# Opening of a decoder-layer kernel: order of the first loads, place of the norm factors in PSUM, and when the half sums are made

## Chip, cores and metric

The kernel runs on the 8 cores of one Trainium2 chip, as one program. Every core computes the first feed-forward part for all tokens and then its own share of the rest; no core waits for another in the stretch that matters here. The metric is the device time of one execution in microseconds, which is that of the slowest core.

## The reference, cut to what matters

One step of a decoder layer. It begins with a macaron feed-forward half step on all 1032 tokens (1024 of the prompt and 8 new ones behind them), and only this part is touched:

```python
def rmsnorm(x, g):
    y = x * rsqrt(mean(x * x, axis=-1, keepdims=True) + EPS)
    return y * g

def swiglu_ffn(x, g, w_gate, w_up, w_down):
    h = rmsnorm(x, g)
    return (silu(h @ w_gate) * (h @ w_up)) @ w_down

xp = xp + 0.5 * swiglu_ffn(xp, ffn1_norm, ffn1_w_gate, ffn1_w_up, ffn1_w_down)   # D_MODEL 1024, D_FF 2816
```

The mixer, the cross attention, a second feed-forward part and the output norm follow.

## The kernel before, in words

x is kept with its features on the 128 partitions (8 planes `k` of 128 features, `KC` = 8, `KH` = 4) and its 1032 tokens as columns, in four quarters `q` of 258 columns (`QW`). The fp32 products are made of three passes each: every operand is split into a rounded "high" part (by ScalarE) and a rest, the "low" part (by VectorE for x, by GpSimd for weights), and TensorE adds high x high, high x low and low x high. The norm's gain is multiplied into x as it is split; its factor per token (1 over the root of the mean square) is multiplied in later, into the products in PSUM.

D_FF is worked off in chunks of 128. The first two chunks (`c` = 0, 1) are "plain": the gate and the up product of each quarter, in four units `u` (gate planes 0 to 3, gate planes 4 to 7, up 0 to 3, up 4 to 7; each unit and quarter is a group of 12 passes, `plain_products`, L842 to 859). The gate of quarters 0 to 3 lies in PSUM banks 0, 1, 4, 5, the up product in banks 2, 3, 6, 7, each in columns 0 to 257 of 512. The products of chunks 0 and 1 with the down weights follow (`down`), and then Strassen-like groups that need sums of halves of x: S1 to S4, made from the parts A11, A12, A21, A22 of x. Each sum needs a copy times gain (`copies`, ScalarE, L508 to 510; into `op_v`, which shares its place with `op_lo`), a sum (`summed_with`, VectorE, L516; `first_sums` for S1 and S2, `second_sums` for S3), a high (`sum_highs`, ScalarE, L514) and a low (`pool_lows`, GpSimd, L533).

The opening, by engine; each engine works its own list in order, and semaphores tie them:

- SP issues the loads: x tiles 0, 1, 2 (512 KB each), the first gate weights (512 KB, 1024 pieces of 512 bytes), x tiles 3 and 4 together, the first up weights, tile 5, the sample tile 8, tiles 6 and 7.
- TensorE (`opening`, L1687) turns the x tiles by transposes (`x_turned`, two banks of four planes each) in the order 0, 1, 2, 3, 4, 5, 8, 6, 7, with products of units and quarters between them. Behind the products of units 0 and 1 of quarters 2 and 3 it spreads the norm factors over the partitions (`spread`, L577 to 587: per third `tt` of 344 columns, products of a factor column with the identity, into banks 6 and 7 by turns), then come units 2 and 3 of quarters 2 and 3. Since these use banks 6 and 7 too, `bank_free` makes them wait until ScalarE has read out the factors. Chunk 1's first group needs bank 0, which is free when silu 0 is done.
- VectorE copies the turned tiles to x (L2528) and makes the lows (L559). Quarter q can be split once the last tile of its window is there: `X_OF_WINDOW` = (0, 1, 2), (3, 4), (5, 8, 6), (7,).
- ScalarE (`first_opening`, L2275) makes the weights' highs (`plain_high`, L1016), the planes' highs (`high`, L554), the squares of the tiles with their sums (`squares`, L567, in place on `x_in`), the root (L572), the copies of the spread factors to `f_rs` (`root`, L590), the copies for S1 and S3, and then the silus (L1030) and highs (L1034) of chunk 0.
- VectorE's evictions of a plain chunk all stand in line 1178: gate times factor, up times factor, gated, low.
- GpSimd makes the weights' lows (L1346 plain, L1333 down, L1330 later) and lows of the half sums.

Of the kernel before, what the change touches and what calls it, by code (L numbers as in the profile page):

```python
# [23 lines left out]
P = 128  # L24
CORES = 8
D_MODEL = 1024
SEQ = 1024
# [37 lines left out]
NTT = 3  # L65
# [119 lines left out]
def hybrid_layer(nc, a, o):  # L185
    ctx = ExitStack()
    with ctx:
# [283 lines left out]
        class Halves(LateNorm):  # L471
# [68 lines left out]
            def pool_lows(self, pool, name):  # L540
                for j in range(KH):
                    self.sum_low(pool, name, j, self.s_pool_low)
            def quarter_factors(self, q):
                return self.s_rs, self.ot + (1, 2, 3, 3)[q]

        class FirstHalves(Halves):
# [18 lines left out]
            def squares(self, act, i):  # L565
                w = TOK[i][1]
                act.activation(x_in[0:w, i, :], x_in[0:w, i, :], ACT.Square,  # L567
                               accum_out=x_stats[0:w, 0, i:i + 1]).then_inc(self.s_sq, 2 if i < QT else KC)
# [8 lines left out]
            def spread(self, pe, tt):  # L577
                pe.wait_ge(self.s_acc, KC * NTT)
                if tt >= 2:
                    pe.wait_ge(self.s_rs, tt - 1)  # L580
                for i, (c0, w) in enumerate(TOK):
                    lo, hi = max(c0, tt * TT), min(c0 + w, (tt + 1) * TT)
                    if lo < hi:
                        mm = pe.matmul(ps[:, 6 + tt % 2, lo - tt * TT:hi - tt * TT],
                                       x_stats[0:w, 2, i:i + 1].to_broadcast([w, P]), ident[0:w, lo - c0:hi - c0],
                                       start=True, stop=True)
                mm.then_inc(self.s_ms, KC)
            def root(self, act, tt):
                act.wait_ge(self.s_ms, KC * (tt + 1))
                act.activation(self.rs[:, tt, :], ps[:, 6 + tt % 2, 0:TT], ACT.Copy).then_inc(self.s_rs, 1)  # L590
            def recips(self, dve):
                pass
            def bank_free(self, pe, q):
                if q >= 2:
                    pe.wait_ge(self.s_rs, (3, 2)[q - 2])

        class SevenFFN:
# [427 lines left out]
            def act(self, act, opening):  # L1025
# [9 lines left out]
                def plain():  # L1035
                    opening()
                    plain_silus(0)
                    self.plain_high(act, 1, 2)
                    self.plain_high(act, 1, 3)
                    plain_highs(0)  # L1040
                    for name in ("S1", "S2", "S3"):
                        self.norm.sum_highs(act, name)
                    self.down_high(act, 0, 0)
                    plain_silus(1)
                    self.down_high(act, 0, 1)
                    plain_highs(1)
                    self.down_high(act, 0, 2)
                    self.down_high(act, 0, 3)
                    self.norm.sum_highs(act, "S4")
                    self.direct_high(act, 1, 0, self.GATE1)  # L1050
                    self.direct_high(act, 1, 0, self.GATE2)
                    self.sum_high(act, 1, 0, self.W_T3)
# [120 lines left out]
            def dve(self, dve):  # L1173
                def plain_chunk(c):
# [11 lines left out]
                    if c == 0:  # L1186
                        self.norm.first_sums(dve)
# [9 lines left out]
                    if c == 0:  # L1197
                        self.norm.second_sums(dve)
# [346 lines left out]
        def _(sp):  # L1545
            sp.dma_start(ident, a["const"][:, C_IDENT:C_IDENT + P]).then_inc(const_in, 16)
            sp.dma_start(vrows[G_FFN1:G_FFN1 + 8, :], a["ffn1_norm"].rearrange("a (k p) -> (a k) p", p=P)).then_inc(const_in, 16)
            for n, (tiles, landed) in enumerate(X_LOADS):
                i = tiles[0]
                if i == QT:  # L1550
                    sp.dma_start(x_in[0:NS, i, :], a["x_sample"]).then_inc(landed, 16)
                else:
                    sp.dma_start(x_in[:, i:i + len(tiles), :],
                                 a["x_prompt"][0, i * P:(i + len(tiles)) * P, :].rearrange("(t p) d -> p t d", p=P)).then_inc(landed, 16)
                if n == 2:
                    ffn1.gate_load(sp, 0)
                elif n == 3:
                    ffn1.up_load(sp, 0)
# [104 lines left out]
        def _(pe):  # L1663
# [23 lines left out]
            def opening():  # L1687
# [30 lines left out]
                ffn1_n.spread(pe, 0)  # L1718
                pe.wait_ge(gains_in, 3)
                ffn1_n.spread(pe, 1)  # L1720
                ffn1_n.spread(pe, 2)
                for u in (2, 3):
                    for q in (2, 3):
                        if u == 2:
                            ffn1_n.bank_free(pe, q)
                        products(u, q, starts_unit=(q == 2))
# [537 lines left out]
        def _(act):  # L2264
# [7 lines left out]
            act.activation(x_stats[:, 2, 15:16], epsc[:, 0:1], ACT.Copy)  # L2272
            act.wait_ge(gains_in, 1)

            def first_opening():  # L2275
                ffn1.plain_high(act, 0, 0)
                for q in range(4):
                    act.wait_ge(*x_taken(X_OF_WINDOW[q][-1]))
                    for k in range(KC):
                        ffn1_n.high(act, q, k)  # L2280
                        if q == 0 and k == KH - 1:
                            ffn1.plain_high(act, 0, 1)
# [3 lines left out]
                    for i in X_OF_WINDOW[q]:  # L2286
                        ffn1_n.squares(act, i)
                ffn1_n.spread_root(act)
                for tt in range(NTT):
                    ffn1_n.root(act, tt)  # L2290
                ffn1.plain_high(act, 1, 0)
                ffn1.plain_high(act, 1, 1)
                act.wait_ge(xt_done, 2 * (QT + 1) + 2)
                ffn1_n.copies(act, "S1", "A22")
                ffn1_n.copies(act, "S3", "A21")
# [607 lines left out]
```

## Time and profile before

| | |
|---|---|
| time, median of 3 runs | 1133.99 us (1132.43 to 1135.36) |
| profiled execution | 1132.96 us |
| its span on the slowest core, core 6 | 1131.1 us (the eight cores: 1125.2 to 1131.1) |
| busy: TensorE, VectorE, GpSimd, ScalarE | 96%, 52%, 42%, 36% |
| mean granted TensorE clock of the cores | 0.989 to 0.993 of full |
| opening up to the first group of chunk 1, core 6 | 56.4 us |

The profile is one execution, taken on core 6 unless another is named. Times are microseconds from the start of the span. A timeline row gives start, duration, engine, line of the kernel, operation, output and inputs, and in brackets how long the engine had been idle before it and what ended that. Passes of TensorE overlap: a group of n passes takes n steps of about 0.12 us, though each row shows 0.28.

### The profile page before, as it was taken

Reading aid. Unit: us, or ns where it says so; the run is one execution under the profiler, and the core shown is the slowest. Engines: PE = TensorE matmul, PEld = TensorE weight load, DVE = VectorE, ACT = ScalarE, POOL = GpSimd, SP = SyncE. Lnnn points to the kernel's source line nnn. Section 1 sums busy time; section 2 is a strip of 40 time slices with the busy share of each in tenths; the row PEclk is TensorE's granted clock in tenths of the full one; section 3 lists DMA queues with packets and bytes.
Section 4 is the critical chain, followed back from the end, with each engine's and each line's share of the span. In section 5 each row is a group of like instructions: output and inputs, shape, how many; then the busy total and the mean of one; then the engine's idle time right before and its main releaser. Section 6 shows DMA issues by size and latency. Waiting matters only on the chain.

```text
span 1131.1 us, 21325 instructions; the slowest of 8 cores (1125.2 to 1131.1 us)
## 1 busy us (share of the span) xinstructions
PE 1090.9 (96%) x8799; PEld 1056.0 (93%) x8799; DVE 589.9 (52%) x1350; ACT 403.2 (36%) x867; POOL 480.6 (42%) x355
## 2 busy tenths in 40 slices
PE   5899999999999999999999999798999999999997
PEld 5899999999999999999899999798868899899997
DVE  5676453543544445355787886972378821322201
ACT  4852423333343333335333342742643232220001
POOL 2167546686677768768697684001010000000000
PEclk8999999999999999999899999899999999999999
DMA  7011112323332431436433411238066256979960
GB/s 229 24 38 57 57 37 77 85 91 107 103 96 84 122 104 57 141 85 218 151 127 128 166 57 62 73 94 242 23 197 197 78 169 204 285 235 283 299 249 20
DMA packets 132899, 145.59 MB, mean 129 GB/s; under 512 B 4312, under 2 KB 113437, under 8 KB 131522
## 3 DMA queue, kind: packets, MB, share of 16 engines
q1 hardware_dynamic: 132209, 139.42, 40.8%
q0 software_dynamic: 448, 4.72, 1.2%
q8 instruction: 70, 1.15, 0.4%
q14 instruction: 26, 0.21, 0.1%
q10 hardware_dynamic: 146, 0.09, 0.0%
HBM read 127.42 MB, written 15.87 MB: 127 GB/s over the span
## 4 chain that ended last, share of the span: by engine, by line
PE 85%; DVE 5%; ACT 2%; DMA 2%; POOL 1%; issue 1%; DVEq 0%; POOLq 0%; ACTq 0%; SPq 0%
PE ps L899 11%; PE ps L894 11%; PE ps L898 11%; PE ps L2226 7%; PE ps L989 5%; PE ps L993 5%; PE ps L992 5%; PE ps L2106 4%; PE ps L2242 4%; PE ps L1873 3%; PE ps L1869 2%; PE ps L1779 2%; DVE h_lo L466 1%; PE ps L938 1%; PE ps L933 1%; PE ps L937 1%
## 5 line engine op out<-in xcount | busy, mean ns | idle before, releaser
L899 PE MATMUL ps<-op_hi_S,home_lo 128*128 128x258 f32 x640 | 181.1, 283 | 0.0
L894 PE MATMUL ps<-op_hi_S,home_hi 128*128 128x258 f32 x640 | 180.6, 282 | 0.0
L898 PE MATMUL ps<-op_lo_S,home_hi 128*128 128x258 f32 x640 | 180.1, 281 | 0.0
L894 PE MATMUL ps<-op_hi_A,home_hi 128*128 128x258 f32 x480 | 135.7, 283 | 0.4 <-DVE ps L1225 0.4
L899 PE MATMUL ps<-op_hi_A,home_lo 128*128 128x258 f32 x480 | 135.7, 283 | 0.0
L898 PE MATMUL ps<-op_lo_A,home_hi 128*128 128x258 f32 x480 | 135.4, 282 | 0.0
L1225 DVE TENSOR_TENSOR ps<-st_copy,ps 128x258 f32<-128x258 f32 x98 | 40.9, 429 | 165.3 <-PE ps L899 143.8
L894 PEld LDWEIGHTS ps<-op_hi_S,home_hi 128*128 128x128 f32 x640 | 120.8, 189 | 0.0
L898 PEld LDWEIGHTS ps<-op_lo_S,home_hi 128*128 128x128 f32 x640 | 120.7, 189 | 0.0
L899 PEld LDWEIGHTS ps<-op_hi_S,home_lo 128*128 128x128 f32 x640 | 120.6, 188 | 0.0
L1330 POOL TENSOR_TENSOR home_lo<-home_v,home_hi 128x512 fp32r<-128x512 f32 x80 | 106.0, 1337 | 33.7 <-ACT home_hi L1004 32.2
L989 PE MATMUL ps<-g_hi,home_hi 128*128 128x258 f32 x384 | 109.8, 286 | 3.1 <-DVE x_res L1297 2.8
L992 PE MATMUL ps<-g_lo,home_hi 128*128 128x258 f32 x384 | 109.4, 285 | 0.0
L993 PE MATMUL ps<-g_hi,home_lo 128*128 128x258 f32 x384 | 109.3, 285 | 0.0
L1330 POOL TENSOR_TENSOR home_lo<-f_raw,home_hi 128x512 fp32r<-128x512 f32 x60 | 77.6, 1307 | 69.6 <-ACT home_hi L1004 69.6
L1297 DVE SCALAR_TENSOR_TENSOR x_res<-ps,x_res 128x258 f32<-128x258 f32 x224 | 85.1, 417 | 22.6 <-PE ps L993 22.5
L894 PEld LDWEIGHTS ps<-op_hi_A,home_hi 128*128 128x128 f32 x480 | 90.4, 188 | 0.6 <-DVE ps L1225 0.6
L898 PEld LDWEIGHTS ps<-op_lo_A,home_hi 128*128 128x128 f32 x480 | 90.6, 189 | 0.0
L899 PEld LDWEIGHTS ps<-op_hi_A,home_lo 128*128 128x128 f32 x480 | 90.5, 189 | 0.0
L1004 ACT ACTIVATE home_hi<-home_v 128x512 fp32r<-128x512 f32 x80 | 50.5, 631 | 95.1 <-POOL home_v L1341 95.0
L2226 PE MATMUL ps<-hg,ring_b 128*128 128x132 f32 x704 | 79.7, 276 | 0.0
L2226 PEld LDWEIGHTS ps<-hg,ring_b 128*128 128x128 f32 x704 | 79.4, 190 | 0.0
(424 smaller groups left out, 2609.6 us busy)
## 6 DMA issues: line engine op xcount, KB each, us to landing
g_v<-g_keep SPq DMA_DIRECT2D x28, 516.0 KB, 3.5
f_raw<-in_ffn_w_gate SPq DMA_DIRECT2D x22, 512.0 KB, 4.2
f_raw<-in_ffn_w_up SPq DMA_DIRECT2D x22, 512.0 KB, 4.8
ring_b<-in_ffn_w_gate SPq DMA_DIRECT2D x11, 1024.0 KB, 6.4
ring_b<-in_ffn_w_up SPq DMA_DIRECT2D x11, 1024.0 KB, 8.3
ring_b<-in_ffn_w_down SPq DMA_DIRECT2D x11, 1024.0 KB, 6.9
g_keep<-st SPq DMA_DIRECT2D x8, 1290.0 KB, 7.3
f_raw<-in_ffn_w_down SPq DMA_DIRECT2D x14, 512.0 KB, 4.1
```

What stands on the lines that cost most here:

```text
L894: mm = pe.matmul(out, w, xhi[:, k, q], start=self.STARTS[unit] and k == 0, stop=False, skip_group_check=True)
L898: pe.matmul(out, w, xlo[:, k, q], start=False, stop=False, skip_group_check=True)
L899: mm = pe.matmul(out, lo, xhi[:, k, q], start=False, stop=self.STOPS[unit] and k == KH - 1, skip_group_check=True)
L989: mm = pe.matmul(out, whi, xhi, start=(p in self.SPAN_STARTS and i == 0), stop=False, skip_group_check=True)
L992: pe.matmul(out, whi, xlo, start=False, stop=False, skip_group_check=True)
L993: mm = pe.matmul(out, wlo, xhi, start=False, stop=(p in self.SPAN_STOPS and i == 1), skip_group_check=True)
L1004: act.activation(home_hi[h][:, :], src[:, :], ACT.Copy).then_inc(self.high[0], 1)
L1297: dve.scalar_tensor_tensor(out=x, in0=ps[:, self.SPAN_BANKS[j], 0:QW], scalar=0.5, in1=x, op0=ALU.mult, op1=ALU.add).then_inc(self.added, 1)
L1330: pool.tensor_tensor(home_lo[h][:, :], src[:, :], home_hi[h][:, :].bitcast(F32), ALU.subtract).then_inc(self.low[0], 1)
L2106: mm = pe.matmul(ps[:, OUT_BANK[n % OUTS_HELD], 0:W], ring1.slot(unit)[:, c0:c0 + P], src[:, k, :], start=(k == 0), stop=(k == KC - 1))
L2226: mm = pe.matmul(ps[:, bank, 0:W], ring2.slot(unit)[:, c0:c0 + P], hg[:, k, :], start=(k == 0), stop=(k == KC - 1))
L2242: mm = pe.matmul(ps[:, mb, 0:W], ring2.slot(unit)[:, c0:c0 + P], gated[:, c, :], start=(c == 0), stop=(c == FF_CHUNKS - 1))
```

## The change

It touches only the opening:

- SP: the first gate load is issued ahead of x tile 2 instead of behind it.
- ScalarE: its first instruction is a square root instead of a copy. The squares of tiles 0 and 1 come ahead of the gate's highs, and both gate highs ahead of quarter 0's planes; the squares of (2, 3), (4, 5) and (8, 6, 7) come behind the planes of quarters 0, 1 and 2, none behind those of quarter 3. Each square waits for its tile's transposes.
- The spread is one block of 11 products into the free columns of banks 0 to 5; four copies take them out (`factors`), and `bank_free` is gone.
- The copies for S1 and S3 come behind the silus and highs of chunk 0, VectorE's `first_sums` behind its last low. GpSimd's low of S1 waits for the S2 sum, which reads what that low overwrites.

```diff
             def pool_lows(self, pool, name):
                 for j in range(KH):
+                    if name == "S1":
+                        pool.wait_ge(*self.sum_known("S2", j))
                     self.sum_low(pool, name, j, self.s_pool_low)
             def quarter_factors(self, q):
-                return self.s_rs, self.ot + (1, 2, 3, 3)[q]
+                return self.s_rs, (3, 4, 4, 4)[q]
...
             def squares(self, act, i):
                 w = TOK[i][1]
+                act.wait_ge(xt_done, 2 * X_TURNS.index(i) + 3)
...
-            def spread(self, pe, tt):
+            FACTORS = [(i, 384, P, i * P) for i in range(6)] + [(i, 260, 64, 6 * P + 64 * i) for i in range(4)] + [(4, 260, NS, SEQ)]
+            def spread(self, pe):
                 pe.wait_ge(self.s_acc, KC * NTT)
...
+                for bank, col, w, c0 in self.FACTORS:
+                    i, r0 = divmod(c0, P)
+                    rows = TOK[i][1]
+                    mm = pe.matmul(ps[:, bank, col:col + w], x_stats[0:rows, 2, i:i + 1].to_broadcast([rows, P]), ident[0:rows, r0:r0 + w],
+                                   start=True, stop=True)
+                mm.then_inc(self.s_ms, 1)
+            def factors(self, act):
+                act.wait_ge(self.s_ms, 1)
+                rs = self.rs.rearrange("p a b -> p (a b)")
+                for bank, count, col, w, c0 in ((0, 4, 260, 64, 6 * P), (4, 1, 260, NS, SEQ), (0, 3, 384, P, 0), (3, 3, 384, P, 3 * P)):
+                    act.activation(rs[:, c0:c0 + count * w].rearrange("p (i n) -> p i n", i=count), ps[:, bank:bank + count, col:col + w],
+                                   ACT.Copy).then_inc(self.s_rs, 1)
...
                     plain_highs(0)
+                    act.wait_ge(xt_done, 2 * (QT + 1) + 2)
+                    self.norm.copies(act, "S1", "A22")
+                    self.norm.copies(act, "S3", "A21")
...
-                    if c == 0:
-                        self.norm.first_sums(dve)
...
                     if c == 0:
+                        self.norm.first_sums(dve)
                         self.norm.second_sums(dve)
...
-                if n == 2:
+                if n == 1:
                     ffn1.gate_load(sp, 0)
...
-                ffn1_n.spread(pe, 0)
+                ffn1_n.spread(pe)
                 pe.wait_ge(gains_in, 3)
-                ffn1_n.spread(pe, 1)
-                ffn1_n.spread(pe, 2)
                 for u in (2, 3):
                     for q in (2, 3):
-                        if u == 2:
-                            ffn1_n.bank_free(pe, q)
                         products(u, q, starts_unit=(q == 2))
...
-            act.activation(x_stats[:, 2, 15:16], epsc[:, 0:1], ACT.Copy)
+            act.activation(x_stats[:, 2, 15:16], epsc[:, 0:1], ACT.Sqrt)
...
             def first_opening():
+                ffn1_n.squares(act, 0)
+                ffn1_n.squares(act, 1)
                 ffn1.plain_high(act, 0, 0)
+                ffn1.plain_high(act, 0, 1)
                 for q in range(4):
                     act.wait_ge(*x_taken(X_OF_WINDOW[q][-1]))
                     for k in range(KC):
                         ffn1_n.high(act, q, k)
-                        if q == 0 and k == KH - 1:
-                            ffn1.plain_high(act, 0, 1)
                     if q == 0:
                         ffn1.plain_high(act, 0, 2)
                         ffn1.plain_high(act, 0, 3)
-                    for i in X_OF_WINDOW[q]:
+                    for i in ((2, 3), (4, 5), (8, 6, 7), ())[q]:
                         ffn1_n.squares(act, i)
                 ffn1_n.spread_root(act)
-                for tt in range(NTT):
-                    ffn1_n.root(act, tt)
+                ffn1_n.factors(act)
                 ffn1.plain_high(act, 1, 0)
                 ffn1.plain_high(act, 1, 1)
-                act.wait_ge(xt_done, 2 * (QT + 1) + 2)
-                ffn1_n.copies(act, "S1", "A22")
-                ffn1_n.copies(act, "S3", "A21")
```

## Rows read from the trace of the kernel before

**Rows 1.** The page's top: the span, and busy time of each engine.

```profile
span 1131.1 us, 21325 instructions; the slowest of 8 cores (1125.2 to 1131.1 us)
PE 1090.9 (96%) x8799; PEld 1056.0 (93%) x8799; DVE 589.9 (52%) x1350; ACT 403.2 (36%) x867; POOL 480.6 (42%) x355
```

**Rows 2.** Timeline of core 6, TensorE, 0 to 57 us: start, duration, row.

```profile
6.62 4.61 PE L1672 MATMUL ps<-ident,x_in 128*128 128x128 f32 x24 [3.60 <-DMA x_in<-in_x_prompt]
...
17.74 0.55 PE L853 MATMUL ps<-op_hi_A,home_hi 128*128 128x258 f32 x1 [6.52 <-DVE op_lo_A L559]
...
45.25 2.81 PE L584 MATMUL ps<-ident,x_stats 128*128 128x128 f32 x22 [1.00 <-DVE x_stats L576]
48.61 0.39 PE L853 MATMUL ps<-op_hi_A,home_hi 128*128 128x258 f32 x1 [0.55 <-ACT f_rs L590]
...
56.37 0.36 PE L853 MATMUL ps<-op_hi_A,home_hi 128*128 128x258 f32 x1 [1.74 <-ACT f_silu L1030]
```

**Rows 3.** Windows of core 6: PE, PEld, DVE, ACT, POOL busy, granted clock, DMA.

```profile
20.00:25.00 5.00, 5.00 (x29) 5.00 (x29) 4.90 (x8) 4.34 (x9) 2.84 (x2) 0.61 0.73 224
```

**Rows 4.** DMA issues of core 6, issue to landing; last row: SP's timeline.

```profile
x_in<-in_x_prompt SPq DMA_DIRECT2D x1, 512.0 KB, 7.5
...
f_raw<-in_ffn_w_gate SPq DMA_DIRECT2D x1, 512.0 KB, 12.3
...
x_in<-in_x_prompt SPq DMA_DIRECT2D x1, 1024.0 KB, 14.4
...
2.94 0.43 SPq L748 DMA_DIRECT2D f_raw<-in_ffn_w_gate  x1
```

**Rows 5.** Timeline of core 6, VectorE, 0 to 68 us.

```profile
7.77 0.69 DVE L2528 COPY x_res<-ps 128x512 f32<-128x512 f32 x1 [4.47 <-PE ps L1672]
8.62 0.69 DVE L2528 COPY x_res<-ps 128x512 f32<-128x512 f32 x1 [0.16 <-PE ps L1672]
...
25.48 3.30 DVE L559 SCALAR_TENSOR_TENSOR op_lo_A<-x_res,gains,op_hi_A 128x258 fp32r<-128x258 f32 x8 [0.58 <-ACT op_hi_A L554]
...
50.24 6.84 DVE L516 SCALAR_TENSOR_TENSOR op_v_S<-x_res,gains,op_v_S 128x516 f32<-128x516 f32 x8 [0.89 <-ACT op_v_S L510]
...
61.77 5.88 DVE L516 SCALAR_TENSOR_TENSOR op_v_S<-x_res,gains,op_v_S 128x516 f32<-128x516 f32 x4
```

**Rows 6.** Timeline of core 6, ScalarE, 15 to 57 us.

```profile
15.87 1.70 ACT L554 ACTIVATE op_hi_A<-x_res,gains 128x258 fp32r<-128x258 f32 x4
...
42.87 1.28 ACT L572 ACT_TABLE_LOAD   x1
...
46.19 0.46 ACT L590 ACTIVATE f_rs<-ps 128x344 f32<-128x344 f32 x1 [1.72 <-PE ps L584]
...
49.49 5.04 ACT L510 ACTIVATE op_v_S<-x_res,gains 128x516 f32<-128x516 f32 x8
54.55 1.28 ACT L1030 ACT_TABLE_LOAD   x1
55.84 0.66 ACT L1030 ACTIVATE f_silu<-ps 128x258 f32<-128x258 f32 x2
```

**Rows 7.** Groups by line of core 6, ScalarE: count, busy us, mean ns, idle before.

```profile
L567 ACT ACTIVATE x_in<-x_in 128x1024 f32<-128x1024 f32 (+1 forms) x9 | 9.4, 1043 | 0.0
...
L2302 ACT ACT_TABLE_LOAD x1 | 1.3, 1283 | 0.0
```

**Rows 8.** Timeline of core 6, GpSimd, around 62 us.

```profile
61.99 6.82 POOL L533 TENSOR_TENSOR op_lo_S<-op_v_S,op_hi_S 128x516 fp32r<-128x516 f32 x4 [1.79 <-ACT op_hi_S L514]
```

**Rows 9.** Cores view: span and mean granted clock.

```profile
core 1: 1130.6 us, clock 0.990
```

**Rows 10.** Timeline of core 1, TensorE: first product and restart.

```profile
19.19 0.55 PE L853 MATMUL ps<-op_hi_A,home_hi 128*128 128x258 f32 x1 [6.54 <-DVE op_lo_A L559]
...
59.43 0.36 PE L853 MATMUL ps<-op_hi_A,home_hi 128*128 128x258 f32 x1 [1.75 <-ACT f_silu L1030]
```

**Rows 11.** Waits of core 1, 22 to 60 us: total, times, longest.

```profile
PE ps L1672 <- DVE x_res L2528: 2.4, 2, 1.8
```

More of the change, by code:

```diff
@@ L576, in spread_recip @@
                 dve.reciprocal(x_stats[:, 2, 0:QT + 1], x_stats[:, 1, 0:QT + 1]).then_inc(self.s_acc, KC * NTT)
-            def spread(self, pe, tt):
+            FACTORS = [(i, 384, P, i * P) for i in range(6)] + [(i, 260, 64, 6 * P + 64 * i) for i in range(4)] + [(4, 260, NS, SEQ)]
+            def spread(self, pe):
                 pe.wait_ge(self.s_acc, KC * NTT)
[L579 to L590, printed above, removed]
+                for bank, col, w, c0 in self.FACTORS:
[10 more added lines that the diff above has]
+                                   ACT.Copy).then_inc(self.s_rs, 1)
             def recips(self, dve):
                 pass
-            def bank_free(self, pe, q):
-                if q >= 2:
-                    pe.wait_ge(self.s_rs, (3, 2)[q - 2])
         class SevenFFN:
```

## The prediction

> **What bounds the kernel now.** I first read the top of the page: TensorE is busy for 96% of a span of 1131.1 us, and no other engine passes 52% [rows 1]. So time is won only where TensorE stands still or runs at its lower clock, and work removed elsewhere counts only if TensorE waited for it. Next I read TensorE's timeline over the opening, the only stretch that the diff touches, and looked for rows with an idle time in brackets. On core 6, the slowest, it turns the first three tiles of x from 6.62 us on, stands 6.52 us, and starts its first product at 17.74. From there on it has work back to back until it stops three times within 12 us: 1.00 us ahead of the spread of the norm factors at 45.25, 0.55 ahead of 48.61 (the bank of the third quarter is not read out), and 1.74 ahead of 56.37 (the first silu is not done) [rows 2]. After 56.37 it has no gap until far behind the stages that this diff touches. The clock comes next: between 20 and 25 us the granted clock averages 0.61, so it was at 1.2 GHz until about 24 us and at 2.4 GHz after it; the first six microseconds of products go at half speed [rows 3]. Last come the loads, since the first wait ends with one.
>
> **Part 1, the order of the first loads.** The diff swaps two issues on SP's queue: the 512 KB of the first gate weights now go ahead of the third x tile. On core 6 the third tile landed 7.5 us after its issue (at about 10.0) and the gate, issued at 2.94 as the next load, after 12.3, so at 15.2 [rows 4]. All later loads keep their place. The bytes that must be through before a product can start are the same four loads in both orders, since the first quarter of columns is 258 wide and takes two columns from the third tile. So I take it that the last of the four lands at 15.2 as before, and that it is now the tile. Its bounds: 10.0, if what held the gate up is the gate's own (it then lands late and the tile doesn't), and 17.8, where the double tile behind it landed (14.4 after an issue at 3.4) [rows 4].
> The Trainium skill (DMA: Bandwidth & Descriptors, section on queues, rings and completion order) says that each DMA engine takes the descriptors of one queue in ring order. By that the fourth load of the row ends where the fourth ended before, which is the value I take.
> Behind the tile lies more work than lay behind the gate. Before: gate lands 15.2, ScalarE rounds it and then the first operand plane from 15.87, first product 17.74: 2.5 us from landing [rows 2, 4, 6]. After: eight transposes and two copies. The first tile shows their price: transposes from 6.62, first copy at 7.77, second at 8.62 and done at 9.31, so 2.7 us; TensorE is cold in both [rows 2, 5]. Then one plane's high on ScalarE (4 in 1.70, so 0.42), its low on VectorE (8 in 3.30, so 0.41) and hand-overs of about 0.15 [rows 5, 6]: 1.2 to 1.3. Together 4.0 us. **The first product starts 1.5 us later.** The loads behind (double tile 17.8, up weights, the rest) already land ahead of their use, so a later start neither gains nor loses on them, and half clock is still paid from the first product on.
>
> **Part 2, the squares.** Nine squares of 1.04 us each ran between the operand planes [rows 7]. The first two move into ScalarE's idle time ahead of the gate, and the last goes ahead of the fourth quarter's planes. The waits added in front of them are on transposes that are long done, except for the square of tile 3, behind which the second quarter's planes queue; those need tile 4 anyhow. So planes 2 to 4 come 1 us or more earlier relative to the start, and the root follows directly on the last plane: a square and a table load of 1.28 [rows 6] leave the path between them. The load moves to the very first ScalarE instruction, which had one anyhow. Squares and roots share a table set: the later stage where they alternate pays one load [rows 7]. The sums are then known 2.3 us earlier, TensorE is the later one of the two, and the stop of 1.00 is gone.
>
> **Part 3, the spread.** Eleven products in 22 passes before and after (2.81 us [rows 2]), on the same 1032 columns: no gain in work. But they now go to columns 260 and up of banks 0 to 4 and 384 and up of banks 0 to 5, whose groups are closed, not to banks 6 and 7. So the next products need not wait until ScalarE has copied: the 0.55 is gone. Four copies replace three (0.46 for 344 columns [rows 6]; 256, 8, 384 and 384 columns make 1.4), one after the other.
>
> **Part 4, the half sums.** ScalarE's eight copies (5.04 us) and VectorE's eight sums (6.84) leave the path between factors and silu [rows 5, 6]. What is late next is worked out from the spread's end, E: factors at E+1.4, two weight highs (0.5 each) at E+2.4, silu's table 1.28, first silu 0.4 [rows 6], so it can be used at E+4.3. TensorE meanwhile has four groups of 12 passes, from 48.61 to 1.74 ahead of 56.37, 6.0 us [rows 2]. The silu is 1.5 us early and the stop of 1.74 is gone.
> The moved work must fit behind it. Call the restart Z (56.37 before). ScalarE, behind the silus, two weight highs and the four gated highs (1.1 each, in turn with VectorE), copies from Z+3.5 to Z+8.6; VectorE's 12 sums start at Z+4.3 and end at Z+17: 8 took 6.84 alone, and 4 took 5.88 beside four GpSimd lows of 6.82 [rows 5, 8], so 10.3 plus 2.5. VectorE's next task, chunk 1's gates, was waiting for nobody until Z+19, where TensorE ends the first group that must then be evicted (the 13th of chunk 1, at 1.44 each). The down product starts at Z+23 and needs the first low then, as before. GpSimd's new wait (the S1 low after the S2 sum) holds behind it the first down weights' low: S1 lows end at Z+16, ScalarE's high of the down weights, queued behind the sums' highs, at Z+18.5, GpSimd's low at Z+20, against Z+23. S3's lows push the second down low to Z+26, and SP's next gate load waits for that one; its weights are wanted only in the Strassen-like group behind the down product (24 tiles of 6 passes of 344 columns, at 0.12 x 344/258 each some 23 us, so to Z+46), and even a landing of 12.3 us [rows 4] is hidden. **Cost nothing**, with margins of 1.5 to 4 us; without them each late microsecond is one of the total.
>
> **The sum.** Core 6: three stops of 1.00 + 0.55 + 1.74 = 3.3, and 0.1 (an estimate) for each refill of a drained array, 3.6 saved; 1.5 paid; 2.1 net. Other cores gain more. Core 1 (1130.6, only 0.5 behind [rows 9]) needs 40.2 us from its first product to the restart, 19.19 to 59.43, where core 6 needs 38.6; it also waited 2.4 for VectorE's copies of x [rows 10, 11]. Those copies queue behind lows that queue behind squares, which part 2 thins out: 1.6 more, so 3.7. And on core 6 the clock rose 6 us after the first product [rows 2, 3]; where it rises up to 3 us sooner, the 1.4 us that this brings was lost in such waits and no longer is (an estimate; I have no row of a core where it shows). So 2.1 to 5.1 by core; the slowest core decides, and I take 3.5. The profiled execution took 1132.96 (1131.1 and 1.9 around it), 1.0 under the median of 1133.99; taken off the median: **1130.5**.
>
> **The rivals.**
> A, the tile isn't late (the 10.0 bound): the product starts when the gate allows it, nothing is paid, 5.0 gained, 1129.0. For it: on core 6 the gate took 5.2 us after the tile for bytes that took 1.7 a tile. Against: then the gate's own slowness would stay too.
> B, the tile lands with the double tile at 17.8: the start is 4 us late, the saving is gone, 1134.
> C, slower: VectorE and GpSimd hold each other up where the sums now lie, between chunk 0's last low and chunk 1's first eviction. The price: each of GpSimd's four S1 lows (1.7 each) held fully ahead of a sum makes 10.3 + 6.8 = 17.1, so sums to Z+21.4 instead of Z+17. From the last sum to chunk 1's first low lie some 4.4 us (four gates, silu, gated, high, low, about 0.4 each with their hand-overs), so from Z+18.6 on each microsecond is paid: 2.8. S3's four lows then fall on chunk 1's evictions, at the same price another 6.8 at most. It turns the change slower than before once 3.5 is paid, and ends at 9.6 paid, 1140; I take the middle of its slower part, 1138. Against: before, the same four lows stretched the sums by 2.5 in all.
> The Trainium skill (SBUF — State Buffer, section on who interferes with whom) says that a VectorE instruction with two SBUF inputs and a GpSimd one block each other for a whole instruction. By that alone the sums could wait for all 6.8, which is rival C; the rows above show 2.5.
> D, it doesn't do what it says: the silu stays late, because the factors, highs and table load take over 6 us. 1.7 of the saving goes: 1132.
>
> **How the numbers follow.** Chances: forecast 0.57 (1128.9 to 1132), A 0.14, B 0.14, C 0.08, D 0.07. A measurement tells about 0.3% (3.4 us) from nothing, so the line is 1130.6, through the middle of my forecast: faster 0.29 + 0.14 = 0.43; same 0.28 + 0.14 + 0.07 = 0.49; slower 0.08. The range leaves out C's end and half a microsecond of A: 1127.5 to 1134.5.
>
> **What would show it.** Right: the wait ahead of the first product ends with a copy of x, not a weight, and the start is 1 to 2 us later on each core; no idle time ahead of the spread, of the products behind it, or of the first group of chunk 1; 34 to 35 us from first product to restart; no idle time ahead of the down product. Wrong: a start as early as before (A), one 4 us late (B), idle time released by VectorE at Z+23 (C), one released by the silu (D).

## The result and the profile after

The changed kernel takes 0.9949 of the time before (95% interval 0.9925 to 0.9972): 1127.9 us (1127.75 and 1128.07) against a median of 1133.6, 5.7 us less. Forecast was 1130.5 in 1127.5 to 1134.5, so 3.5 us less; the range holds the time, the size is 2.2 us short. Two more executions (1242.9 and 1266.5) had one die at 0.82 to 0.86 of the clock and are left out, and since the clock was lowered in all the experiments below, for the kernel before too, their times are compared only with those taken beside them and settle no small difference.

The top of the page of the changed kernel, and its cores view (span and mean granted clock):

```profile
span 1125.9 us, 21334 instructions; the slowest of 8 cores (1122.0 to 1125.9 us)
```

```profile
core 1: 1124.9 us, clock 0.995
...
core 6: 1122.8 us, clock 0.992
core 7: 1125.9 us, clock 0.992
```

Core 6 took 1131.1 before [rows 1] and takes 1122.8 now; core 1 took 1130.6 [rows 9] and takes 1124.9. I read core 6 again, as before. Its TensorE timeline after the change:

```profile
6.29 3.52 PE L1675 MATMUL ps<-ident,x_in 128*128 128x128 f32 x16 [3.22 <-DMA x_in<-in_x_prompt]
12.91 1.97 PE L1675 MATMUL ps<-ident,x_in 128*128 128x128 f32 x8 [3.10 <-DMA x_in<-in_x_prompt]
16.90 0.55 PE L854 MATMUL ps<-op_hi_A,home_hi 128*128 128x258 f32 x1 [2.02 <-DVE op_lo_A L561]
...
28.08 1.06 PE L1675 MATMUL ps<-ident,x_in 128*128 128x128 f32 x8 [0.71 <-DVE x_res L2524]
...
42.04 2.65 PE L586 MATMUL ps<-ident,x_stats 128*128 128x128 f32 x22
44.62 0.39 PE L854 MATMUL ps<-op_hi_A,home_hi 128*128 128x258 f32 x1
...
50.48 0.28 PE L854 MATMUL ps<-op_hi_A,home_hi 128*128 128x258 f32 x1
...
73.49 0.32 PE L934 MATMUL ps<-f_ghi,home_hi 128*128 128x344 f32 x1
```

They answer to [rows 2]. All three stops are gone: the spread at 42.04, the products behind it at 44.62 and the first group of chunk 1, at 50.48 (the 49th row behind the spread, four groups of 12), have no bracket. From first product to restart it is 33.6 us (38.6 before; 34 to 35 were forecast), from the restart to the first product of the down part (73.49) 23.0. The start is where the forecast missed: 16.90, not 1.5 us behind the 17.74 of before. The wait has moved as it said, into two pieces of 3.10 and 2.02, and it ends with the tile of x. But that tile was there at 12.91, where the forecast had 15.2.

DMA issues of core 6 after, issue to landing, answering to [rows 4]:

```profile
x_in<-in_x_prompt SPq DMA_DIRECT2D x1, 1024.0 KB, 13.7
f_raw<-in_ffn_w_gate SPq DMA_DIRECT2D x1, 512.0 KB, 9.0
```

The gate took 12.3 as the fourth load and takes 9.0 as the third.

The granted clock from 20 to 25 us, 0.61 before [rows 3]:

```profile
20.00:25.00 5.00, 5.00 (x46) 5.00 (x45) 4.05 (x8) 5.00 (x12) 2.54 (x2) 1.00 0.78 205
```

So TensorE was granted 2.4 GHz in the whole window, where it had 1.2 GHz for most of it. ScalarE, VectorE and GpSimd of the same core show where the moved work lies. The first row ends the wait at the start: a copy of x (L2524) releases it. The next two show the root (L575) right behind the last planes, with no table load between them:

```profile
15.64 3.31 ACT L556 ACTIVATE op_hi_A<-x_res,gains 128x258 fp32r<-128x258 f32 x8 [3.02 <-DVE x_res L2524]
...
36.42 3.31 ACT L556 ACTIVATE op_hi_A<-x_res,gains 128x258 fp32r<-128x258 f32 x8
39.63 0.29 ACT L575 ACTIVATE x_stats<-x_stats,epsc 128x9 f32<-128x9 f32 x1
44.73 1.22 ACT L593 ACTIVATE f_rs<-ps 128x256 f32<-128x256 f32 x4 [4.81 <-PE ps L586]
45.81 1.17 ACT L1017 ACTIVATE home_hi<-f_raw 128x512 fp32r<-128x512 f32 x2
47.00 1.28 ACT L1031 ACT_TABLE_LOAD   x1
48.29 0.66 ACT L1031 ACTIVATE f_silu<-ps 128x258 f32<-128x258 f32 x2
...
53.54 5.04 ACT L510 ACTIVATE op_v_S<-x_res,gains 128x516 f32<-128x516 f32 x8
```

```profile
54.29 12.66 DVE L516 SCALAR_TENSOR_TENSOR op_v_S<-x_res,gains,op_v_S 128x516 f32<-128x516 f32 x12 [0.19 <-ACT op_v_S L510]
66.88 1.42 DVE L1182 TENSOR_TENSOR ps<-ps,f_rs 128x258 f32<-128x258 f32 x4
```

```profile
59.25 6.48 POOL L533 TENSOR_TENSOR op_lo_S<-op_v_S,op_hi_S 128x516 fp32r<-128x516 f32 x4 [6.60 <-ACT op_hi_S L514]
68.22 1.29 POOL L1336 TENSOR_TENSOR home_lo<-f_raw,home_hi 128x512 fp32r<-128x512 f32 x1 [2.48 <-ACT home_hi L1023]
```

All that TensorE waits for on this core between 18 and 90 us (view of waits: total, times, longest):

```profile
PE ps L1675 <- DVE x_res L2524: 0.7, 1, 0.7
```

The same over the eight cores, as means of one row on each (the last load's landing is the gate's issue plus its time, or the row in which TensorE starts on the third tile):

| | before | after |
|---|---|---|
| last of the first four loads lands | 14.9 | 13.6 |
| first product | 17.39 (15.57 to 19.19) | 17.43 (16.45 to 18.36) |
| first product to first product of the down part | 62.31 | 57.22 |
| from there to the end of the span | 1048.6 | 1049.6 |
| span | 1128.2 | 1124.2 |

So 5.1 us are won between the first product and the down part, nothing is paid ahead of them, and 1.0 is lost later. Of that 1.0 I can name only 0.3: one wait for VectorE in a later stage (line 990, 2.8 us) was 2.2 to 2.3 on four cores before and is 2.8 on all now. The slowest core wins 5.2 us and the mean 4.0. With this goes a start that varies less from core to core, by 1.9 us and not 3.6; that the change causes this is not shown, as with the same order in later runs the start varied by 1.9 to 3.1.

### The profile page after: what moved, and what is told of

It reads as the page before. It is cut to its first block, busy times and chain, and to the rows that moved or that the text cites. A ratio compares the mean times of both kernels' runs of the same rounds, so it can differ in the third digit from the quotient of the medians.

```text
span 1125.9 us, 21334 instructions; the slowest of 8 cores (1122.0 to 1125.9 us)
## 1 busy us (share of the span) xinstructions
PE 1088.3 (97%) x8799; PEld 1053.8 (94%) x8799; DVE 590.0 (52%) x1350; ACT 401.9 (36%) x867; POOL 478.4 (42%) x355
## 4 chain that ended last, share of the span: by engine, by line
PE 87%; DVE 5%; DMA 3%; POOL 2%; ACT 1%; issue 1%; SPq 0%; DVEq 0%; POOLq 0%; ACTq 0%
PE ps L900 11%; PE ps L895 10%; PE ps L899 10%; PE ps L2225 7%; PE ps L990 5%; PE ps L994 5%; PE ps L993 5%; PE ps L2105 4%; PE ps L2241 4%; PE ps L1872 3%; PE ps L1868 2%; PE ps L1778 2%; DMA f_raw<-in_ffn_w_up 2%; DVE h_lo L466 1%; PE ps L939 1%; PE ps L934 1%
```

## The experiments

Two theories stood at the beginning. **The order costs nothing by itself** (the forecast's 1.5 is wrong in kind), or **it costs what the forecast says and something else gives it back**. For the second there was a suspect in the packet records of the trace: the 31 rows of the convolution (62 KB, issued from ScalarE's queue). Before, their packets lie between 9.9 and 14.1 us on core 6, just where the gate's lie; after, between 11.3 and 17.8, nearly all behind the gate. The kernel before took 1198 to 1241 us beside these runs, so I read first products and waits, means of the eight cores unless one is named; a time is a ratio to the kernel before taken beside it, with a 95% interval. The mean of eight first products is good to 0.2 to 0.4 us, in one run (the old order in the changed kernel, below) to 0.7 (an estimate from the scatter between cores).

**The order alone**, in the kernel before.

```diff
-                if n == 2:
+                if n == 1:
                     ffn1.gate_load(sp, 0)
```

> The kernel before with the first gate load issued ahead of the third x tile, nothing else. My forecast's theory (the last of the four loads lands when it did, 14.9 us as a mean of the cores): the third tile lands at 14.9 and the first product starts at 18.9, 1.5 us later than before (mean 17.4), whole time up by 1.5. The other theory, read from the changed kernel's trace (the order itself makes the last load land 1.4 us sooner): tile at 13.5, first product at 17.4 to 17.9, whole time within 0.5 us of before. From first product to the down product 62.3 us in both, as before.

One execution took 1199.4 us, one of the kernel before 1198.5. First product at 17.12, 62.4 us from there to the down part: both as before. The order alone neither costs nor brings anything while the stops behind it stay. This holds though the granted clock from 15 to 22 us averages 0.86 here and 0.54 before.

**The old order in the changed kernel** (the same edit backwards).

> The changed kernel with the gate load back behind the third x tile. Gate lands at 14.9 (mean of the cores) again; behind it come two weight highs, one plane's high and low, so the first product starts 2.6 to 3.1 us later, at 17.5 to 18.0 against 17.4 of the changed kernel. If the order of the loads is worth nothing, first product within 0.3 us of 17.4; if the changed order is worth what its tile gained (1.4 us), 17.9 or later. From first product to the down product 57.2 in both theories.

First product at 17.08, gate landed at 14.7, no stop of the old ones back, waits of 0.2 to 1.7 for x; 58.7 us to the down part where the new order needed 57.2 in its first profile. Here too the start is the same. That the old order is slower behind the start was a surprise; it is taken up below.

**The rows of the convolution out of the way**, in the kernel before.

```diff
-            act.dma_start(cwrows[:, :], a["conv_w"][0]).then_inc(gains_in_d, 16)
...
                     if q == 0:
+                        act.dma_start(cwrows[:, :], a["conv_w"][0]).then_inc(gains_in_d, 16)
                         ffn1.plain_high(act, 0, 2)
```

> The kernel before with the load of the 31 conv rows (62 KB, ScalarE's queue) issued behind the first quarter's planes instead of at 5.3 us. Theory Q (these rows go over one DMA engine, where they alternate piece by piece with the gate's small pieces and hold that engine's share of the gate up): the gate lands 2 to 2.6 us sooner (31 pieces of 84 ns), at 12.3 to 12.9 as a mean, first product at about 15. Theory G (the gate's 1024 small pieces are slow by themselves): gate at 14.9, first product at 17.4 as before.

The gate landed at 13.15 instead of 14.90 and the first product came at 15.64 instead of 17.39, 1.75 us sooner; 2 to 2.6 had been expected of the gate. This is the thing that gave the 1.5 us back: 62 KB that no product of the opening needs. At the rate of a tile (512 KB in 1.7 us, as the forecast has it) they would take 0.2 us; they cost more than eight times that. The profile of the kernel before shows the same without an edit. On six cores all 31 packets of the rows started before the gate had landed, and it landed at 14.2 to 16.7. On core 5 five had, and it landed at 13.1; on core 7 twenty-two, and it landed at 13.6. Core 6 with the rows late, ScalarE and TensorE (before, the gate landed at 15.2 and the product started at 17.74 [rows 2, 4]):

```profile
12.27 0.63 ACT L1016 ACTIVATE home_hi<-f_raw 128x512 fp32r<-128x512 f32 x1 [6.13 <-DMA f_raw<-in_ffn_w_gate]
```

```profile
14.68 0.55 PE L853 MATMUL ps<-op_hi_A,home_hi 128*128 128x258 f32 x1 [3.37 <-DVE op_lo_A L559]
```

The gate stays slow by its own account as well: with the rows away it still lands 3.1 us behind the third tile, while the tiles ahead of it land 1.7 to 1.8 apart (6.59, 8.28, 10.09, 13.15). What makes up that part was not tested.

The Trainium skill (DMA: Bandwidth & Descriptors, section on queues, rings and completion order) says that each DMA engine goes round-robin between the queue rows it has work for; its section on why a DMA adds 16 to its semaphore says that a copy runs on the largest number of engines up to 16 that divides its outer dimension. By these, 31 rows run on one engine and share it with that engine's part of the gate. The traces fit: on no core of the kernel before or of the changed one does any of the 31 packets overlap another, and they take 3.8 to 8.0 us in all. Which engine a packet took no run here shows.

**The rows twice**, in the changed kernel.

```diff
+                pe.wait_ge(sem("extra_in"), 16)
...
+            act.dma_start(x_in[64:64 + CONV_WIDTH, QT, 0:CONV_DIM], a["conv_w"][0]).then_inc(sem("extra_in"), 16)
             act.dma_start(cwrows[:, :], a["conv_w"][0]).then_inc(gains_in_d, 16)
```

> The changed kernel with the 31 conv rows loaded twice on ScalarE's queue (the second copy into rows that nothing reads). Theory Q: one engine has 62 KB more, so what stands behind on that engine (third tile, double tile, up weights) lands later: the third tile by up to 2.6 us (13.5 to 16), the up weights by 2.6 or more. Theory G: landings as in the changed kernel (third tile 13.5).

First product at 17.02: no later, where up to 2.6 later had been held possible for the third tile. The loads behind pay instead: the up weights land at 23.2, against 20.6 in the changed kernel. TensorE's timeline of core 0, where both waits are new:

```profile
17.68 0.55 PE L854 MATMUL ps<-op_hi_A,home_hi 128*128 128x258 f32 x1 [2.03 <-DVE op_lo_A L561]
24.71 1.09 PE L1675 MATMUL ps<-ident,x_in 128*128 128x128 f32 x8 [0.83 <-DMA x_in<-in_x_prompt]
26.69 0.39 PE L854 MATMUL ps<-op_hi_A,home_hi 128*128 128x258 f32 x1 [0.89 <-POOL home_lo L1349]
```

Four cores wait for a tile of x that is in time in the changed kernel (0.8 to 2.1 us), seven for the up weights' low (0.5 to 0.9). So in the new order the rows' packets fall behind the loads that the start needs, and the price moves to those behind them.

**Each of the other parts undone alone**: the half sums back to their old place (copies on ScalarE, sums on VectorE), the spread into banks 6 and 7 as before, the squares behind their quarters (with them the old place of the gate's second high and a table load ahead of the root). The diffs show their main lines.

```diff
+                act.wait_ge(xt_done, 2 * (QT + 1) + 2)
+                ffn1_n.copies(act, "S1", "A22")
+                ffn1_n.copies(act, "S3", "A21")
...
+                    if c == 0:
+                        self.norm.first_sums(dve)
...
-                        self.norm.first_sums(dve)
```

> The changed kernel with ScalarE's eight copies and VectorE's first sums back ahead of the silus. By the prediction's part 4 the stop ahead of chunk 1's first group comes back, and longer than before since the spread no longer holds the products: 5.0 us of copies less the margin of 1.5, so 3.5 us of idle time released by the silu; from first product to the down product 60.5 to 60.9 instead of 57.2. If the sums are hidden anyway (rival), 57.2.

```diff
-                ffn1_n.spread(pe)
+                ffn1_n.spread(pe, 0)
                 pe.wait_ge(gains_in, 3)
+                ffn1_n.spread(pe, 1)
+                ffn1_n.spread(pe, 2)
...
+                        if u == 2:
+                            ffn1_n.bank_free(pe, q)
```

> The changed kernel with the spread in thirds into banks 6 and 7 and the wait for their copies. By part 3 the stop of 0.5 to 0.6 us ahead of the third quarter's up product comes back and little else: first product to down product 57.8 to 57.9 instead of 57.2. If the one block costs more than it saves (rival), at or under 57.2.

```diff
-            act.activation(x_stats[:, 2, 15:16], epsc[:, 0:1], ACT.Sqrt)
+            act.activation(x_stats[:, 2, 15:16], epsc[:, 0:1], ACT.Copy)
...
-                ffn1_n.squares(act, 0)
-                ffn1_n.squares(act, 1)
...
-                    for i in ((2, 3), (4, 5), (8, 6, 7), ())[q]:
+                    for i in X_OF_WINDOW[q]:
                         ffn1_n.squares(act, i)
```

> The changed kernel with ScalarE's old order of squares and gate highs, and a table load ahead of the root. By part 2 the root comes 2.3 us or more later: idle time ahead of the spread of about 1.0 us on the cores whose clock rises late, and more waits for copies of x (up to 2.4 us) on those where it rises early: first product to down product 58.2 to 59.5. The first product itself starts where the last gate high is no longer ahead of the planes but the first one is: 0 to 0.2 us different. If the squares were hidden (rival), 57.2.

Each brings back its own stop and no other. TensorE's timelines, one fence for each kernel, in the order of the edits (cores 0, 2 and 3):

```profile
53.81 0.36 PE L854 MATMUL ps<-op_hi_A,home_hi 128*128 128x258 f32 x1 [3.09 <-ACT f_silu L1031]
```

```profile
46.36 0.39 PE L856 MATMUL ps<-op_hi_A,home_hi 128*128 128x258 f32 x1 [0.55 <-ACT f_rs L593]
```

```profile
29.84 1.06 PE L1675 MATMUL ps<-ident,x_in 128*128 128x128 f32 x8 [0.83 <-DVE x_res L2523]
...
44.98 2.76 PE L586 MATMUL ps<-ident,x_stats 128*128 128x128 f32 x22 [1.03 <-DVE x_stats L579]
```

The silu's stop is 3.1 on all eight cores (3.5 had been expected), the bank's 0.55 on all eight, and the root's 1.0 on five; with the squares back the waits for x are 0.5 to 2.3 us, against 0.3 to 1.3. From first product to the down part they need 63.1, 59.9 and 61.2 us. The expectations said 60.5 to 60.9, 57.8 to 57.9 and 58.2 to 59.5, counted from 57.2; but these runs had only 0.91 to 0.93 of the clock from 40 to 74 us, and at 0.90 the changed kernel itself needed 59.3 (below, taken at another time). Against that the three cost 3.7, 0.6 and 1.9. The silu's stop is larger than the 1.74 of before: the time that squares and spread win is handed on to the next stop as long as the half sums stand in the way. So the half sums carry the other two parts: without them some 1.4 us of theirs would be lost again (3.1 less 1.74).

**Order and rows crossed**, all four taken together. The edits are those above.

> The changed kernel as it is, measured again beside the other three. Every theory: ratio to the kernel before of 0.993 to 0.997, about 5 us faster; first product at 17.4 us (mean of the cores), 5 us fewer from there to the first product of the down part.

> The changed kernel with the old order of loads (gate behind the third tile of x), timed. Theory of the bytes (whichever load is last lands later for being behind the other, and the 4.0 us from a last tile to the first product against 2.5 us from a last gate are made up by the tile landing 1.4 us sooner): the same time as the changed kernel within 0.5 us. The forecast's step (the new order costs 1.5 us): 1.5 us faster than the changed kernel, ratio to it 0.9987.

> The changed kernel, but the load of the convolution's rows (31 rows of 2 KB, on one of the 16 DMA engines) is issued behind the high planes of the first quarter of the gate. Theory of the one engine (on it the rows' packets alternate with those of the gate, so that gate and third tile end late): third tile lands about 1.8 us sooner than 13.5, first product at 15.6 us, about 1.8 us faster than the changed kernel, 1126; the rows themselves are used tens of us later and cost nothing. Rival (the last load is late from its own issue and its own bytes alone): first product stays at 17.1 to 17.4 us and the time is that of the changed kernel.

> Both edits: the old order of loads and the late load of the convolution's rows. Theory of the one engine, with the order worth nothing: gate lands at 13.1 us, first product at 15.6 us, the time of the kernel with the late load alone within 0.5 us. If the order costs what the forecast said and only the rows hid it: first product 1.5 us sooner than in the kernel with the late load alone.

| changed kernel with | last load lands | first product | down part begins | ratio to before |
|---|---|---|---|---|
| new order, rows early (as it is) | 13.3 | 16.91 | 76.23 | 0.9950 (0.9932 to 0.9968) |
| old order, rows early | 15.0 | 17.39 | 77.93 | 0.9972 (0.9956 to 0.9987) |
| new order, rows late | 13.2 | 17.05 | 76.31 | 0.9955 (0.9936 to 0.9974) |
| old order, rows late | 13.3 | 15.75 | 75.55 | 0.9940 (0.9922 to 0.9956) |

TensorE's timeline of core 4 with the rows late, first in the new order, then in the old one:

```profile
13.57 1.54 PE L1675 MATMUL ps<-ident,x_in 128*128 128x128 f32 x8 [3.00 <-DMA x_in<-in_x_prompt]
17.14 0.55 PE L854 MATMUL ps<-op_hi_A,home_hi 128*128 128x258 f32 x1 [2.02 <-DVE op_lo_A L561]
```

```profile
6.08 5.34 PE L1675 MATMUL ps<-ident,x_in 128*128 128x128 f32 x24 [2.97 <-DMA x_in<-in_x_prompt]
15.69 0.55 PE L854 MATMUL ps<-op_hi_A,home_hi 128*128 128x258 f32 x1 [4.27 <-DVE op_lo_A L561]
```

This settles the start. From the last landing to the first product it is 2.4 us on every core with the gate last, and 3.3 to 4.0 with the tile last. With the rows out of the way the last load lands at the same time in both orders (13.2 and 13.3), as the forecast had it, and the new order starts 1.30 us later (17.05 against 15.75), 3.85 us behind the landing instead of 2.45. With the rows early, the old order pays 1.64 for them (17.39 against 15.75) and the new one nothing (16.91 against 17.05). All the profiles taken agree: with the rows early the new order starts at 16.9 to 17.5 (six profiles) and the old one at 17.1 to 17.4 (three); with the rows late the old order starts at 15.6 to 15.8 (three). My expectation that late rows would also bring the third tile forward was wrong: behind the gate it doesn't meet them.

In time, the old order with rows early is 1.0022 (1.0008 to 1.0036) of the changed kernel, 2.7 us more, though it starts only 0.5 later. That difference stands on cores 4 to 7, which end last here (1.0023 on their mean); on cores 0 to 3 the two agree (0.9994, give or take 0.0016). The profiles show 1.2 us of it behind the start (60.5 to the down part against 59.3). The granted clock may be the reason: from 15 to 22 us it averages 0.54 over the cores of the old order against 0.68, from 22 to 30 us 0.91 against 1.00. That is argued, and the next experiment speaks against a full price for it. The best of the four, old order and late rows, is 0.9989 (0.9973 to 1.0005) of the changed kernel: likely a little faster, but not told apart from it.

**The clock tested by itself**: the best of the four with twelve transposes more in TensorE's wait for the gate. Nothing reads their result.

```diff
+                for _n in range(12):
+                    pe.transpose(ps[:, 1, 0:P], ident[:, :], ident[:, :])
                 pe.wait_ge(gains_in, 1)
                 ffn1.unit_known(pe, 0, 0)
```

> The changed kernel with the old order of loads and the late load of the convolution's rows, and 12 more transposes of the identity (into a bank that nobody reads before its first product) in the 3 to 4 us in which TensorE waits for the first gate unit. Their result is used by nothing. Theory of the clock (a part of what the new order is worth comes from a clock that rises sooner, since TensorE idles 3 and 2 us in two pieces ahead of the first product in place of 4 to 6 in one; the granted clock of 15 to 22 us was 0.54 in the old order and 0.68 to 0.73 in the new): the clock of 15 to 22 us rises from 0.59 to 0.8 or more, with the first product at 15.8 us as before; 0.2 of 7 us is 1.5 us of TensorE's work, so the first product of the down part comes 1 to 1.5 us sooner after the first product than in the kernel without them (59.8 us), ratio to the kernel before 0.992 to 0.993. Rival (the clock doesn't depend on these transposes, or the copies of x end last anyway): clock of 15 to 22 us at 0.6, or a higher clock and longer waits for x; ratio 0.994.

Windows of core 4, without and with them:

```profile
15.00:22.00 7.00, 5.97 (x29) 5.70 (x30) 5.98 (x11) 5.71 (x12) 4.33 (x4) 0.55 0.87 282
```

```profile
15.00:22.00 7.00, 5.61 (x46) 5.19 (x45) 6.69 (x12) 5.72 (x13) 3.94 (x4) 1.00 0.95 309
```

And the same core's timeline, without and with them, where the next tile is turned:

```profile
28.20 1.07 PE L1675 MATMUL ps<-ident,x_in 128*128 128x128 f32 x8 [0.32 <-DVE x_res L2524]
```

```profile
17.26 0.39 PE L854 MATMUL ps<-op_hi_A,home_hi 128*128 128x258 f32 x1 [0.74 <-DVE op_lo_A L561]
...
27.58 1.06 PE L1675 MATMUL ps<-ident,x_in 128*128 128x128 f32 x8 [1.28 <-DVE x_res L2526]
```

The clock rises as the theory says, to 0.86 on the mean of the cores from 0.59, with the first product at 15.82. But the time doesn't follow: 0.9949 (0.9938 to 0.9960) of the kernel before, where 0.992 to 0.993 was expected. On core 4 TensorE waits 0.96 us longer for the copies of x and 0.4 longer for the second operand plane, and is 0.6 us ahead at 28 us, not the 3 us that 0.45 of 7 us at the full clock would be. All eight cores agree: the wait for the second plane is 0.7 us on each, where seven had 0.3, and the waits for x average 0.8 against 0.4; both end with VectorE. The rival's second half holds: VectorE bounds this stretch. From first product to down part it took 59.1 us against 59.8, but in this run the chip also granted more clock between 40 and 74 us (0.925 against 0.905, 0.7 us of 34), so the difference is no gain.

## Why the prediction was right or wrong

**Part 1, the start.** This is the step that failed, in one term: "I take it that the last of the four lands at 15.2 as before". It landed at 13.6 on the mean of the cores, where the gate had landed at 14.9. The other term held: 4.0 us from landing to first product were said and 3.99 measured on core 6 (12.91 to 16.90). So the +1.5 us became 0.0 on the mean (17.39 and 17.43) and -0.84 on core 6. What the forecast lacked was a fifth load, on another queue: the rows of the convolution, which cost the gate 1.6 to 1.8 us and cost nothing to a tile behind it. With them moved away, the order's price is 1.30 us, near the forecast's 1.5; that price and the one of the rows just cancel, and nothing in the forecast foresaw it. SP's loads did land in the order of their issue (core 6 after: 6.3, 7.8, gate 11.5, tile 12.9, double tile 17.3), but two queues were at work.

**Part 2, the squares.** Right. The stop of 1.0, which six of eight cores had, is gone, and comes back on five when the squares go back. The waits for copies of x fall from a mean of 1.2 to 0.8 us.

**Part 3, the spread.** Right: 0.55 gone, and 0.55 back on every core with the old spread. The four copies took 1.22 where 1.4 was worked out.

**Part 4, the half sums.** Right, and closely. With E at 44.7 the first silus run at 48.29, E+3.6, and are usable at about E+4.0 (E+4.3 said). With Z at 50.48 the twelve sums run from Z+3.8 to Z+16.5 (Z+4.3 to Z+17 said; 12.66 us against 10.3 plus 2.5), GpSimd's S1 lows end at Z+15.3 (Z+16), its low of the down weights at Z+19.0 (Z+20), and the down part begins at Z+23.0 without a wait. One difference in the working is off: 6.0 less 4.3 leaves the silu 1.7 us early, not 1.5.

**The sum.** Mean waits of TensorE behind the first product, up to 80 us, were before 1.2 for x, 0.8 for the root, 0.55 for the bank and 1.75 for the silu; after, 0.8 in all. That is 3.5 us; the forecast had 3.3 on core 6, 0.3 for refills that no run separates, and 1.6 more on a core like core 1. The missing share of clock times its length, from the first product to 40 us, is 2.9 us before and 1.2 after, so at most 1.7 comes from the clock. Together 5.2, and 5.1 was measured. The split is less sure than the sum: of the changed kernel's cores, 0, 1 and 4 had the full clock from 15 us on and need 56.7 to 57.5 us to the down part, the five others 56.6 to 57.9, so part of what a sooner clock gives goes into short waits between products. A second reading agrees better with the parts: the changed kernel in the old order needs 58.7 with the clock as late as before (0.56 of full from 15 to 22 us, 0.54 before), 3.7 less than 62.3, and the last 1.4 come with the new order.

The forecast's own upper end was 5.1 net of the 1.5, so 6.6 saved; its 3.5 was a choice between 2.1 and 5.1 with little to decide it. The 1.5 charged at the start is the larger part of the 2.2 us missed. The measured 1127.9 lies outside the 1128.9 to 1132 given to the forecast itself, and inside the range only by the room left for rival A. That the range holds it is in part luck.

**The rivals.** A's time was nearer (1129.0) but its mechanism isn't what happened: the product starts with the tile, not when the gate allows, and by the crossed runs the tile's price is real. B didn't come (the tile landed at 12.9 on core 6, the double tile at 17.3; by its own terms, 2.6 us later than the forecast's start, its time would have been 1133.1, not 1134), nor C (VectorE's next gates at 66.88 have no idle time before them, and TensorE none at the down part), nor D.

The Trainium skill (SBUF — State Buffer, section on who interferes with whom) would let GpSimd's lows hold VectorE's sums up. The trace agrees by a part only: twelve sums took 12.66 us beside lows of 6.48, where eight took 6.84 alone [rows 5], 10.3 for twelve. So 2.4 us, not 6.5.

**Open**: why the rows' packets start only at 11.3 in the new order and so don't meet the gate, 0.7 of the 1.0 us lost behind the down part, and how much of the 1.4 us behind the start is the clock's. No run settles these.

## What to carry over

List every load in flight at the start, on all queues, before taking one to land where its predecessor in the queue did: a small copy (here 31 rows, 62 KB) can cost a large one on another queue far more than its bytes. Where several stops follow one another on one chain, undoing one shows how much of the others' gain it hands on; price them together. And a clock that rises sooner is worth only what the next engine, here VectorE's copies, can follow.

## What I had not expected of the hardware

- 62 KB on ScalarE's queue hold up 512 KB on SP's by 1.64 to 1.75 us, on the mean of eight cores, though tiles of 512 KB land 1.6 to 1.8 us apart (core 6 before: 6.57, 8.20, 10.02). Where their packets fall behind the gate's, they cost it nothing.
- Twelve transposes in 1.6 us of an otherwise idle wait of some 4 us raised the granted clock from 15 to 22 us from 0.59 to 0.86. The new order's split wait does the like without them: 0.54 to 0.56 in the three kernels with the old order and early rows, 0.68 to 0.89 in the eight with the new order. The time behind the start fell by less than the clock gave: by nothing that can be told with the transposes, and by nothing with the new order in the kernel before.
